# Bias wait, row sum, two modulation pages and Fourier banks moved at the head of a two-block transformer kernel

**Trace summary.** The page is one execution under the profiler, slowest core; times in us unless marked ns, Lnnn a source line. Parts: engine busy times, 40 slices in busy tenths (PEclk is TensorE's granted clock), DMA queues, the critical chain, the costliest instruction groups (busy, mean ns, idle before and its releaser), DMA issues.

```text
span 2235.2 us, 41850 instructions
## 1 busy us (share of the span) xinstructions
PE 2139.0 (96%) x16800; PEld 2045.6 (92%) x16800; DVE 1042.0 (47%) x2314; ACT 861.9 (39%) x899; POOL 1478.0 (66%) x337
## 2 busy tenths in 40 slices
PE   6989699999999999999999999989999999999998
PEld 4779699999999999999999985869999999999998
DVE  4765634445566556533534524255335333562112
ACT  3433433333344434543443433244334333434332
POOL 4727477777767777687787640417776877666884
PEclk9999899999999999999999999989999999999999
DMA  7726455565655566566666530305665666554552
GB/s 280 270 102 262 151 224 227 225 226 225 225 207 191 223 224 229 205 244 241 249 223 242 208 113 2 113 22 225 244 245 187 252 241 240 208 216 153 179 187 94
DMA packets 63936, 448.46 MB, mean 201 GB/s; under 512 B 7680, under 2 KB 8800, under 8 KB 9824
## 3 DMA queue, kind: packets, MB, share of 16 engines
q1 hardware_dynamic: 61888, 441.65, 53.4%
q10 hardware_dynamic: 1952, 5.44, 0.7%
HBM read 446.01 MB, written 1.05 MB: 200 GB/s over the span
## 4 chain that ended last, share of the span: by engine, by line
issue 37%; PE 31%; POOL 30%; DVE 1%; DMA 0%; POOLq 0%; ACT 0%; ACTq 0%; DVEq 0%
POOL WL L514 29%; PE bank L563 9%; PE bank L565 9%; PE bank L564 9%; PE bank L597 1%; PE bank L618 1%; PE bank L619 1%; PE bank L622 1%; PE bank L588 0%; DMA INVF<-in_invf 0%; DVE RT L1461 0%; DVE bank L1442 0%; POOL R L544 0%; POOLq L550 0%; POOL R L545 0%
## 5 line engine op out<-in xcount | busy, mean ns | idle before, releaser
L514 POOL TENSOR_TENSOR WL<-raw,WH 128x2048 fp32r<-128x2048 f32 x316 | 1459.4, 4622 | 722.6 <-ACT WH L1171 722.6
L563 PE MATMUL bank<-YH,WH 128*128 128x256 f32 x2944 | 842.0, 286 | 4.0 <-DVE YL L1493 3.6
L564 PE MATMUL bank<-YL,WH 128*128 128x256 f32 x2944 | 834.5, 283 | 0.0
L565 PE MATMUL bank<-YH,WL 128*128 128x256 f32 x2944 | 834.2, 283 | 0.0
L1171 ACT ACTIVATE WH<-raw 128x2048 fp32r<-128x2048 f32 x316 | 603.3, 1909 | 463.1 <-PE bank L565 416.4
L563 PEld LDWEIGHTS bank<-YH,WH 128*128 128x128 f32 x2944 | 566.0, 192 | 17.5 <-issue 8.2
L564 PEld LDWEIGHTS bank<-YL,WH 128*128 128x128 f32 x2944 | 566.4, 192 | 0.6 <-issue 0.5
L565 PEld LDWEIGHTS bank<-YH,WL 128*128 128x128 f32 x2944 | 566.3, 192 | 0.0
L1539 DVE TENSOR_TENSOR bank<-bank,SIL 128x256 f32<-128x256 f32 x174 | 75.2, 432 | 835.0 <-ACT SIL L1199 835.0
L563 PE MATMUL bank<-HH,WH 128*128 128x256 f32 x1392 | 397.0, 285 | 3.0 <-DVE HL L1545 2.5
L565 PE MATMUL bank<-HH,WL 128*128 128x256 f32 x1392 | 390.3, 280 | 0.0
(11 more groups left out here) (274 smaller groups left out, 1905.1 us busy)
## 6 DMA issues: line engine op xcount, KB each, us to landing
raw<-in_pages SPq DMA_DIRECT2D x316, 1024.0 KB, 4.8
mraw<-in_mpages SPq DMA_DIRECT2D x98, 1024.0 KB, 6.8
R<-in_mpages SPq DMA_DIRECT2D x4, 1024.0 KB, 16.4
HT<-in_acts ACTq DMA_DIRECT2D x1, 1024.0 KB, 14.2
CT<-in_mpages SPq DMA_DIRECT2D x1, 1024.0 KB, 19.5
raw<-in_mpages SPq DMA_DIRECT2D x1, 1024.0 KB, 25.3
CT<-in_acts ACTq DMA_DIRECT2D x1, 1024.0 KB, 4.7
out<-XR ACTq DMA_DIRECT2D x4, 256.0 KB, 2.1
```

The lines of the kernel that those rows point to most:

```text
L514: nc.gpsimd.tensor_tensor(WL[:, p % SLOTS, :], raw[:, p % SLOTS, :], WH[:, p % SLOTS, :].bitcast(f32), ALU.subtract).then_inc(s_lo, 1)
L563: mm(out, w[0], x[0], start=start, stop=False, skip_group_check=True)
L564: mm(out, w[0], x[1], start=False, stop=False, skip_group_check=True)
L565: return mm(out, w[1], x[0], start=False, stop=stop, skip_group_check=True)
```

**Old kernel.**

| what | value |
|---|---|
| time, median of 3 (range) | 2236.5 us (2236.22 to 2237.24) |
| profiled execution: time, span | 2237.0 us, 2235.2 us |
| TensorE busy over the span | 2139.0 us (96%) |
| VectorE, ScalarE, GpSimd busy | 1042.0, 861.9, 1478.0 us |
| TensorE busy in 0-10, 10-20, 20-30, 40-50 us | 0.05, 8.67, 6.25, 7.69 us |
| granted TensorE clock in 20-30, 30-40, 40-50, 50-60 us | 0.95, 0.71, 0.83, 1.00 |
| TensorE busy and clock in 110-120 us | 5.45 us, 0.89 |
| TensorE busy in 160-180 and in 200-220 us | 20.00 us of 20 in each |
| DMA in 10-20, 30-40, 40-50 us | 424, 79, 126 GB/s |

**Reference program.**

```python
c_act = jax.nn.silu(c)
mod = c_act @ w_ada[l] + b_ada[l]
sh1, sc1, gt1, sh2, sc2, gt2 = jnp.split(mod, N_ADA, axis=-1)
u = modulate(rmsnorm(h, g_norm_mix[l]), sh1, sc1)
z = u @ w_in[l]
q_lat, kv_lat, k_rope, f_in, gate_logits = jnp.split(z, IN_SPLITS, axis=-1)
a = mla_attention(q_lat, kv_lat, k_rope, positions, ...) @ w_branch_attn[l]   # 8 heads
f = jnp.fft.fft2(ug, axes=(1, 3), norm='ortho').real                          # fourier_mix
fo = fourier_mix(f_in) @ w_branch_fourier[l]
merged = jax.nn.sigmoid(ga) * a + jax.nn.sigmoid(gf) * fo
h = h + gt1[:, None, :] * (merged @ w_out[l])
...   # 32 experts, then a second block with five feed-forward passes
```

**Modification.** VectorE waits for the biases ahead of the addition that reads them, and not ahead of its first sum. On TensorE the row sum of page 5 comes ahead of the four short products of the first sums, and that of page 7 right behind them. On the queue of transfers modulation pages 8 and 9, then `wkr` and `rota`, then weight page 2 come ahead of the other eight small tables; `wkr` and `rota` now wait for three row sums, not four. Fourier's first step has four banks where it had two; two of them are those of the transposes of heads 0 and 1. VectorE copies its four tiles two at a time, behind the maximum of head 1 and behind that of head 2, where it copied all four ahead of the maximum of head 2.

```diff
@@ (order of the PSUM tiles)
         for h in range(H1 + 3):
             if h == 2:
-                tile("fd", 4, (3, 4), "dve")
+                tile("fd", 4, (3, 4, 5, 2), "dve")
@@ (queue of transfers)
-            MODS_BEHIND = {2: (8, 9), 5: (10,), 6: (11,), 12: (12, 13), 14: (14,), 15: (15,), 16: (16,), 17: (17,),
+            MODS_BEHIND = {5: (10,), 6: (11,), 12: (12, 13), 14: (14,), 15: (15,), 16: (16,), 17: (17,),
                            18: (18,), 19: (19,), 21: (20,)}
             for p in range(1, PA["moe"]):
                 if p == SLOTS - 1:
+                    for m in (8, 9):
+                        mod_page(m)
+                    sp.wait_ge(sem("row_summed"), 3)
+                    sp.dma_start(WKR, small["wkr"]).then_inc(sem("in_small"), 16)
+                    sp.dma_start(ROTA, small["rota"]).then_inc(sem("in_small"), 16)
                     sp.wait_ge(sem("row_summed"), len(BY_PE))
-                    for dst, src in ((WKR, small["wkr"]), (ROTA, small["rota"]), (IDENT[:], small["ident"]),
+                page(p)
+                if p == SLOTS - 1:
+                    for dst, src in ((IDENT[:], small["ident"]),
                                      (DFTD, small["dftd"]), (DFTS, small["dfts"]), (WRT[:], small["wrt"]),
...
                         sp.dma_start(dst, src).then_inc(sem("in_small"), 16)
-                page(p)
                 for m in MODS_BEHIND.get(p, ()):
                     mod_page(m)
@@ (TensorE)
             row_sum(1)
             norm(0)
+            row_sum(2)
             column_sum(0)
             column_sum(1)
             row_turn(0)
             row_turn(1)
-            row_sum(2)
+            row_sum(3)
             column_sum(2)
             row_turn(2)
-            row_sum(3)
             column_sum(3)
             row_turn(3).then_inc(s_modp, len(FIRST))
@@ (VectorE)
             dve.wait_ge(sem("ones"), 1)
-            dve.wait_ge(sem("in_mb"), 16)
             dve.wait_ge(sem("in_vecs"), 16)
...
             v.tensor_copy(ROWS[3], PS[4][0:1, 0:FU]).then_inc(sem("last_row_copied"), 1)
+            dve.wait_ge(sem("in_mb"), 16)
             dve.wait_ge(s_modp, len(FIRST))
...
             for h in range(H1 + 4):
-                if h == 2:
-                    for t in range(4):
+                if h < H1:
+                    max1(h)
+                if h in (1, 2):
+                    for t in (2 * h - 2, 2 * h - 1):
                         tb, fp = t // 2, t % 2
                         ps = filled(dve, "fd", t)
                         free(v.tensor_copy(U2[:, tb, :, fp * S:(fp + 1) * S].rearrange("p c (q n) -> p q c n", q=2),
                                            ps[:, :].rearrange("p (q c n) -> p q c n", q=2, c=2)), "fd", t)
-                if h < H1:
-                    max1(h)
                 if 1 <= h <= H1:
                     norm1(h - 1)
```

**Outcome.** About level: a run takes 0.36% less time than it did.

| | before | after |
|---|---|---|
| median (range) | 2236.36 us (2231.51 to 2237.78), 6 runs | 2226.9 us (2225.24 to 2229.55), 6 runs |
| profiled execution: time, span | 2237.0, 2235.2 us | 2229.55, 2227.7 us |
| TensorE busy | 2139.0 us | 2136.1 us |

The ratio is 0.9964 with a 95% interval of 0.9953 to 0.9975. The profiled execution of the changed kernel is the slowest of its six; a second set of six runs gave a median of 2226.6 us beside 2234.69 us for the kernel before (8.1 us faster), and its profiled execution (2226.48 us, span 2224.7) is the more usual one. The profiled execution of the kernel before (2237.0 us) lies above the medians of all its sets (2234.69 to 2236.36), so differences between profiles come out somewhat larger than those of the medians.

A forecast was written before the change was run, and what follows sets the result against it. The chain through both engines summing the first modulation pages bounds the kernel up to the first normalisation, TensorE from the projections on; 8.0 + 2.3 + 3.0 = 13.3 us faster gives 2223.2 us, range 2218.5 to 2228.5.

The forecast's parts named there:

- Bias addition 8.0 us earlier: First modulation pages: without VectorE's early wait for the biases, the bias addition comes near 35.1 us instead of 43.12.
- All of it reaching the normalisation: From the bias addition to the first normalisation: the 8.0 us gained at the addition shift all that follows.
- Page 8's wait gone, 2.3 us: Modulation pages 8 and 9 leave earlier onto nearly idle queues, so page 8's product no longer waits for its sum: 2.3 us.
- Four banks for Fourier's first step, 3.0 us: Ahead of attention: the 4.55 us gap goes, but head 0's transpose waits for the fourth copy, near 118.7 instead of 121.7.
- a small bonus, the clock: TensorE's clock may give back a little more, since shorter gaps precede the products; no size given.
- None lost later: From the projections on TensorE stays the limit, so none of the 13.3 us is hidden behind another engine.
- Slower by 15 us because the divisions of all eight heads meet a GpSimd pass: Attention: all eight VectorE divisions take 2.56 us, not 0.69, adding 15.0 us, time 2238 us; chance of slower 0.02.

**Why the prediction was right, and which of its steps failed.**

The forecast was 2223.2 us, 13.3 us faster, with a range of 2218.5 to 2228.5; the kernel took 2226.9 us, 9.5 us faster. A second set of runs gave 8.1 us (2226.6 beside 2234.69). The direction and the range held; the sum was too large by 3.8 us.

**The main cause of the gain** is the wait for the biases ahead of VectorE's first sum. It held VectorE until 19.61 us, while the first page was there by 6.62. With that wait moved alone the kernel took 2230.84 us, against 2236.16 for the kernel before beside it: 5.3 of the 9.5 us. The rest shows only with Fourier's part in: the whole change without it took 2230.96 us, with it 2226.9 and 2226.6.

**Bias addition 8.0 us earlier: nearly.** It came at 36.15, not 35.1, 7.0 us earlier. VectorE's last sum did end near 32, and page 7 landed near 30.2 as forecast. I kept the 1.2 us that lay between the last row sum and the addition, but the change leaves two more groups of short products behind that row sum. The four groups and their switches took 2.2 us (33.81 to 36.0). The diff showed that.

**All of it reaching the normalisation: wrong, and the largest miss.** I let the 8.0 us of the addition stand for all that follows. They shrank to 4.0 us at the next operation, the gains of the norm (`NA_`), a VectorE operation of 128x8 elements with two inputs in SBUF. It came at 36.36 us, in the middle of GpSimd's pass over weight page 1 (to 40.10), and took 3.77 us, ending with the pass. With GpSimd's pass over page 1 held back until the normalisation's tiles were scaled, it took 0.17 us and the first scaled tile started at 36.64 instead of 40.16. That kernel took 2232.9 us, as the pass then fell on two later operations of the same normalisation, so no run shows the time without any hold. A sum with one of its inputs in PSUM, at 32.01 us and inside GpSimd's pass before that, took its usual 0.48 us. The timeline of the kernel before already had the pattern: there the gains took 0.79 us and ended at 44.12, as GpSimd's pass did at 44.09, and a head's division took 2.56 us beside a pass and 0.69 without one. I used this as the way to a slower kernel, only for the divisions, and did not ask which operation right behind the addition would meet a pass. The Trainium skill, page "SBUF — State Buffer", section "Who interferes with whom", states that a VectorE instruction with two SBUF inputs contends with a GpSimd instruction that reads SBUF, and calls the contention on their shared port pair an exclusive lock; the traces agree, with 3.77 us beside the pass and 0.17 without it.

**Page 8's wait gone, 2.3 us: right in size, wrong in reason, so in part luck.** TensorE's wait ahead of the product of modulation page 8 did vanish. That product came 5.4 us earlier in one profiled execution of the changed kernel and 6.15 in the other, the 4.0 us above and the vanished wait of 2.34, less what the clock took (0.55 and 0.68 in 42 to 48 us, 0.84 before). I laid this to moving pages 8 and 9 forward in the queue. With the bias wait moved alone and the queue as before, page 8 still came 2.1 us late for VectorE, and TensorE did not wait: its product stood at 54.33, against 54.85 and 55.56 with the whole change. The page left 7.1 us earlier there too (39.92 against 47.05 us), since it stands behind the last row sum, and the products ahead of it moved by only 3.9 us, because the gains were held. The earlier pages and the new order of row sums brought nothing that can be measured (2230.84 us without them, 2230.96 with them, both without Fourier's part). By my estimate that would change without the hold: the products ahead would end 3.6 us sooner (40.26 less 36.64), near 50.7, and page 8's sum was ready at 53.66 with the old queue and at 51.36 with the new one. No run tests this.

**Four banks for Fourier's first step, 3.0 us: near, but it varies.** The forecast that the transpose of head 0 would wait for the fourth copy held, with 3.17 us of waiting, and it stood 8.3 us behind the maximum of head 0 where it had stood 11.5: 3.2 us. From that maximum to the sum behind attention the kernel before took 30.6 us, the changed one 26.8 us in one profiled execution and 29.6 in the other: 3.8 or 1.0 us. What I had as a small bonus, the clock, is the difference between these two: in one it stayed at 1.00 behind the gap of 3.17 us, in the other it fell to 0.50 for six microseconds. By the medians the part is worth 4.1 us on top of the rest (2226.9 against 2230.96), or 2.9 if each is taken against the kernel before beside it (8.1 less 5.2, with the second set), and alone it made no difference that can be measured (2234.99 us beside 2234.69). Why it is worth so much more on top of the rest is left open. The wait for the fourth copy costs little: with the fourth tile in an idle bank TensorE waited 1.46 us, for the division of head 0, and the kernel took 2226.3 us. With two banks the gap is 4.55 us, and the eight products behind it took 3.37, 3.78 and 3.62 us in the profiles of the three kernels with two banks, where the eight ahead of it took 1.89. The Trainium skill, page "TensorE: Matmul & The Clock Gate", section "HAM oscillation — how this bites in real kernels", has it that waits between bursts of products throttle TensorE again; the trace agrees with the clock of 0.50 in 113 to 119 us, and the other execution with 1.00 shows that a gap of 3.17 us need not do so. In two other kernels with that gap, one with Fourier's part alone and one with GpSimd's pass held back, the clock fell as well.

**None lost later: right.** The 10.1 us that stood behind attention in the more usual profiled execution were 10.5 us at the end of the span, the 6.6 us of the other 7.5. Both are taken against one profile of the kernel before that lies above its medians.

**Slower by 15 us because the divisions of all eight heads meet a GpSimd pass: did not happen.** Only head 0's did, 2.58 us. GpSimd has no page to pass over from 110.5 us on until attention is done. The 15.0 us also counted head 0, whose division already took 2.56 us before: seven divisions at 1.87 us more are 13.1 us, and the time by that way would have been 2236.3 us and not 2238.

**What to carry to other kernels.**

A wait belongs ahead of the instruction that reads the data, not at the head of an engine's program: here one early wait for a small late transfer cost 5 us of 2236. When a step moves earlier, read what the other engines do at its new time, above all GpSimd passes beside VectorE operations with two SBUF inputs, since a tiny operation then takes as long as the rest of the pass (here 3.77 us and not 0.17). When one profile gives a part another worth than the times do, look at where the profiled execution lies among its runs, and take a second profile before building on it.

**What the runs showed of the hardware that I had not expected.**

Of VectorE operations held by back-to-back GpSimd passes, one gets through at each end of a pass: with the passes put on the last two tiles of a normalisation, two operations of 0.48 us took 9.14 us together, one ending 0.3 us behind each of two passes of some 4.7 us.

The same kernel, with the same gap of 3.17 us on TensorE, came out of it at full clock in one execution and at half clock for 6 us in another, and the two stand 3.6 us apart behind attention, 0.7 us of that from ahead of it. Where it fell, the clock was at 0.50 from 112.2 us on, 0.7 us before the gap ended. The changed kernel's twelve runs lie between 2224.95 and 2229.55 us.
